# A transformer layer on eight cores: a new order of loads and projections, and five feed-forward groups started early for one part of the rows

**Profiler page.** The page is one execution under the profiler, slowest core; times in us unless marked ns, Lnnn a source line. Parts: engine busy times, 40 slices in busy tenths (PEclk is TensorE's granted clock), DMA queues, the critical chain, the costliest instruction groups (busy, mean ns, idle before and its releaser), DMA issues.

```text
span 472.2 us, 7431 instructions; the slowest of 8 cores (464.4 to 472.2 us)
## 1 busy us (share of the span) xinstructions
PE 350.6 (74%) x2663; PEld 192.3 (41%) x2698; DVE 205.4 (43%) x346; ACT 190.5 (40%) x344; POOL 104.2 (22%) x137
## 2 busy tenths in 40 slices
PE   0130735989888649969583647999999999599994
PEld 0120322545446324424232424555555656244441
DVE  1122101453426413333425384887777777222242
ACT  4320011776645404745562322655545554131211
POOL 7000120101227401110101010465454334100000
PEclk9999976998979959987987688999999999899998
DMA  8999999982999948951525057299997000001112
GB/s 168 198 188 164 180 282 201 166 217 64 173 203 175 165 87 129 169 95 35 86 46 94 1 86 182 45 152 157 172 174 151 1 2 0 0 29 62 46 45 89
DMA packets 19684, 55.24 MB, mean 117 GB/s; under 512 B 1824, under 2 KB 8384, under 8 KB 17728
## 3 DMA queue, kind: packets, MB, share of 16 engines
q0 software_dynamic: 12976, 39.97, 52.0%
q1 hardware_dynamic: 5808, 11.65, 8.0%
q10 hardware_dynamic: 864, 3.15, 1.9%
HBM read 88.94 MB, written 5.78 MB: 201 GB/s over the span
## 4 chain that ended last, share of the span: by engine, by line
PE 61%; DMA 17%; DVE 6%; issue 5%; ACT 5%; another core or an unknown queue 3%; POOL 2%; ACTq 0%; DVEq 0%; POOLq 0%
PE pp L658 24%; PE pp L733 12%; PE pp L486 11%; DMA wka<-w_a 10%; DMA wm<-w_mod 7%; PE pp L705 4%; PE pp L650 3%; PE pp L478 2%; PE pp L605 2%; DVE junk L933 1%; DVE ytmp L965 1%; ACT PT L856 1%; PE pp L533 1%; PE pp L586 1%
## 5 line engine op out<-in xcount | busy, mean ns | idle before, releaser
L658 PE MATMUL pp<-h2T,wu 128*128 128x260 bf16 (+1 forms) x690 | 116.3, 327 | 2.9 <-DVE h2T L1103 2.0
L658 PEld LDWEIGHTS pp<-h2T,wu 128*128 128x128 bf16 x704 | 68.7, 98 | 49.5 <-issue 4.2
L908 ACT ACTIVATE ta<-pp,cst_s 128x772 f32<-128x772 f32 x44 | 43.3, 991 | 49.9 <-PE pp L658 49.9
L733 PE MATMUL pp<-wd,aT 128*128 128x512 bf16 x259 | 58.4, 386 | 5.7 <-POOL aT L1216 5.4
L1216 POOL TENSOR_TENSOR aT<-ta,ta 128x772 bf16<-128x772 f32 x22 | 40.1, 1822 | 80.3 <-DVE ta L1111 58.1
L1108 DVE SCALAR_TENSOR_TENSOR ta<-pp,cst_s,ta 128x771 f32<-128x771 f32 x44 | 44.8, 1019 | 19.7 <-ACT ta L908 19.6
L856 ACT ACTIVATE PT<-pp 128x516 bf16<-128x516 f32 (+5 forms) x52 | 41.2, 810 | 27.4 <-PE pp L570 15.4
L478 PE MATMUL pp<-identb,xn 128*128 128x128 bf16 x128 | 13.0, 263 | 49.1 <-DVE xn L938 38.7
L1111 DVE SCALAR_TENSOR_TENSOR ta<-pp,cst_s,ta 128x771 f32<-128x771 f32 x44 | 44.9, 1021 | 4.6
L733 PEld LDWEIGHTS pp<-wd,aT 128*128 128x128 bf16 x264 | 26.1, 99 | 37.8 <-issue 7.8
L1193 POOL TENSOR_TENSOR sq<-OT 128x256 bf16<-128x256 f32 (+1 forms) x24 | 14.6, 609 | 108.1 <-DVE OT L1050 108.1
(11 more groups left out here) (179 smaller groups left out, 474.1 us busy)
## 6 DMA issues: line engine op xcount, KB each, us to landing
wm<-w_mod POOLq DMA_DIRECT2D x12, 1024.0 KB, 18.4
wu<-w_up POOLq DMA_DIRECT2D x22, 512.0 KB, 8.4
wd<-w_down POOLq DMA_DIRECT2D x11, 512.0 KB, 14.9
HB<-nabias POOLq DMA_DIRECT2D x4, 580.5 KB, 13.1
xP<-xp SPq DMA_DIRECT2D x4, 512.0 KB, 13.3
xws<-xw ACTq DMA_DIRECT2D x4, 512.0 KB, 16.9
Gbc<-gsc SPq DMA_DIRECT2D x2, 1024.0 KB, 9.6
wo<-w_out POOLq DMA_DIRECT2D x1, 2048.0 KB, 20.8
```

The costliest lines, as they stand in the source:

```text
L658: ins = pe.e.matmul(pu[:, lo:hi], lhsT=wu[g % NWU][:, kc, gv, :], rhs=h2T[:, kc, lo:hi], start=(kc == 0), stop=(kc == 7))
L733: ins = pe.e.matmul(pd[:, hf * 512:(hf + 1) * 512], lhsT=aT[:, g, c0:c0 + 128], rhs=wd[:, g, hf * 512:(hf + 1) * 512], start=(g == 0), sto ...
L908: act.e.activation(out=ta[g % 2][gv][:], in_=pp[UP_PP[u % 4]][:, 0:NH2], func=AF.Identity, bias=cbT[:, ch:ch + 1], scale=cwT[:, ch, 1:2]). ...
```

**Old kernel.**

| | before |
|---|---|
| median of 3 runs | 475.16 us (473.93 to 476.44) |
| profiled execution | 473.24 us, span of the slowest core 472.2 us |
| busy, share of span: PE, DVE, ACT, POOL | 74%, 43%, 40%, 22% |
| time on the chain that ended last: PE, DMA | 61%, 17% |
| prompts' attention with Sample's projections | about 104 to 187 us |
| own attention | about 187 to 255 us |
| feed-forward up, down | about 292 to 407, 407 to 472 us |

**Task.**

```python
h  = modulate(rmsnorm(x, g_mix_pre), sh1, sc1)
qa, ka, va, qb, kb, vb = project(h, w_in)           # Sample: qb, kb with rotary positions
oa, ob = attention of both head groups              # prompts: full; Sample: neighbourhood, window
x  = x + gt1 * rmsnorm(merge_heads(oa, ob) @ w_out, g_mix_post)
h  = modulate(rmsnorm(x, g_ffn_pre), sh2, sc2)
u  = h @ w_up                                       # 1024 -> 2 x 2816
u  = u[t-1]*cw[0] + u[t]*cw[1] + u[t+1]*cw[2] + cb  # along the rows of a sequence
x  = x + gt2 * rmsnorm((silu(gate) * val) @ w_down, g_ffn_post)
```

**Change tried.** Sample's rows are loaded on GpSimd's queue between `w_qa` and `w_va` (before: on ScalarE's queue, once `w_ka` was there). The stores of the prompts' keys and values wait for `w_va`; the gate constants and the halo rows are loaded later. `kaW` and `qaO` run ahead of the prompts' attention, `qb` inside it, and the other wide projections and modulation products have fixed places. The units' order is by halves of the heads. Ten units of the feed-forward part (groups 0 to 4) run early with the prompts' 512 columns (`uP`), six in own attention and four behind it; their 258 columns of Sample (`uO`) run later, between whole units (`uC`). The weights `w_up` are loaded two per head, the last bias tile takes a used buffer, and the down projection waits for each group's product when it comes to it. Memory is laid out anew for that.

```diff
-    wp = [("qaO", c) for c in range(4)] + [("kaW", c, g) for c in range(4) for g in range(2)]
-    ...
-    s += [("up", 0), ("h2",), ("ns", 15), ("t2", 4), ("up", 1), ("t2", 6), ("t2", 5), ("up", 2), ("m2O",)]
+    for c in range(4):
+        s += [("qa", c), ("KT", c), ("ns", 4 + c)]
+    s += [("tp", 4), ("ns", 8), ("tp", 5), ("ns", 9), ("tp", 6), ("tp", 7), ("tp", 8), ("tp", 9), ("mod", 1)]
+    s += [("kaW", c, g) for c in range(4) for g in range(2)] + [("qaO", c) for c in range(4)] + [("V", t) for t in range(4)]
+
+    s += weave(attn(0, NUP), {
+        0: [("vaW", 0)], 1: [("gt", 4), ("gt", 5)], 2: [("vaW", 1)], 3: [("qb", 0)], 4: [("qb", 1)], 5: [("cm", 8)],
+        6: [("qb", 2)], 7: [("qb", 3)], 8: [("vaW", 2)], 9: [("cm", 9), ("kbW", 0)], 10: [("kbW", 1), ("qbO", 0)],
+        11: [("cm", 6), ("qbO", 1)], 12: [("vaW", 3)], 13: [("vbW",), ("vx",)], 14: [("cm", 7), ("qbO", 2)], 15: [("vaW", 4)],
+        16: [("qbO", 3), ("wo", 0, 0)], 17: [("wo", 0, 1)], 18: [("vaW", 5)]})
+    s += weave(attn(NUP, NUP + len(UNITS_O)), {
+        1: [("wo", 1, 0)], 2: [("wo", 1, 1)], 3: [("ns", 10)], 5: [("t2", 0)], 6: [("wo", 2, 0)], 7: [("wo", 2, 1)],
+        8: [("gt", 10)], 9: [("ns", 11)], 10: [("t2", 1), ("gt", 11)], 12: [("wo", 3, 0)], 13: [("wo", 3, 1)],
+        14: [("ns", 12)], 16: [("t2", 2)], 17: [("ns", 13)], 19: [("t2", 3)], 20: [("m2P",)], 22: [("uP", 0)], 26: [("uP", 1)],
+        30: [("uP", 2)], 34: [("uP", 3)], 37: [("uP", 4)], 38: [("uP", 5)]})
+    s += [("wh",), ("wo", 4, 0), ("wo", 4, 1), ("h1",), ("wo", 5, 0), ("wo", 5, 1), ("uP", 6), ("ns", 14), ("h2",), ("uP", 7), ("ns", 15)]
+    s += [("t2", 4), ("t2", 6), ("uP", 8), ("t2", 5), ("uP", 9), ("m2O",)]
+    for k in range(2 * NPAIR - 2 * LEAD):
+        s += [("uC", 2 * LEAD + k)] + ([("uO", k)] if k < 2 * LEAD else [])
+    s += [("dn", d, hf) for d in range(6) for hf in range(2)]
...
+        def up(st):
+            k, u = st
+            g, gv = u // 2, u % 2
...
+            if k == "uP":
+                for kc in range(8):
+                    ins = pe.e.matmul(two(ps[b]), lhsT=w[:, kc, gv, :], rhs=two(h2T[:, kc, 0:514])[:, :, 0:256], start=(kc == 0), stop=(kc == 7))
...
+        def down(st):
...
+            for g in range(NPAIR):
+                pe.wait_ge(pool_a, g)
+                if g < LEAD:
+                    pe.wait_ge(pool_a, ("O", g))
...
         load_w("qa", di["w_a"].ap()[1])
+        for t in range(6):
+            pool.e.dma_start(out=xO[:, t - 2, :] if t in (2, 3) else xws[t if t < 2 else t - 2][:],
+                             in_=di["xw"].ap()[t * 128:(t + 1) * 128, :]).then_inc(l_xw[t].h, l_xw[t].tick("in", 16))
         load_w("va", di["w_a"].ap()[2])
...
+                if st == ("K", 0):
+                    sp.wait_ge(l_w["va"], "all")
```

More of the change, by code:

```diff
@@ L95 @@
 UNITS_O = [(i, part) for i in PAIRS_O for part in (("c0", "c1", "b1", "b2") if i >= 4 else ("c0", "c1", "u1", "u2", "u3"))]
+UNITS_P = [(s, i) for h in range(2) for s in range(2) for i in range(4 * h, 4 * h + 4)]
 NUP = 16
+LEAD = 5
 def oa_segs(part):
@@ L112, in unit_of @@
 def unit_of(u):
-    return (u // 8, u % 8, None) if u < NUP else (2,) + UNITS_O[u - NUP]
+    return UNITS_P[u] + (None,) if u < NUP else (2,) + UNITS_O[u - NUP]
 def first_of_pair(u):
@@ L150, in attn, with weave @@
     return out
+def weave(steps, fill):
+    out = []
+    for k, st in enumerate(steps):
+        out += st + fill.pop(k, [])
+    assert not fill, fill
+    return out
 def schedule():
@@ L191, in schedule, with up_pair @@
+    s += weave(attn(NUP, NUP + len(UNITS_O)), {
[4 rows of a table added]
+    s += [("wh",), ("wo", 4, 0), ("wo", 4, 1), ("h1",), ("wo", 5, 0), ("wo", 5, 1), ("uP", 6), ("ns", 14), ("h2",), ("uP", 7), ("ns", 15)]
[3 more added lines that the diff above has]
+    s += [("dn", d, hf) for d in range(6) for hf in range(2)]
     return s
 SCHED = schedule()
-UP_PP = [3, 0, 1, 2]
+def up_pair(u):
+    k = u - 2 * LEAD
+    return k % 3 if k < 2 * LEAD else (k - 2 * LEAD) % 4
@@ L198, in bank_table @@
+DOWN_PP = [up_pair(40 + d % 4) for d in range(6)]
 def bank_table():
@@ L210, in bank_table @@
             tn += 1
-        elif k in ("K", "kv", "qa", "V", "qb"):
+        elif k in ("K", "kv", "qa", "V") or k in ("kaW", "qaO") and sn == 0:
             b = (4 + pn % 4,)
@@ L224, in bank_table @@
         elif k == "wh":
-            b = (7,)
+            b = (5,)
         elif k == "t2" and st[1] >= 4:
-            b = (4,) if st[1] in (6, 5) else (5,)
-        elif k == "up":
-            b = (2 * UP_PP[st[1]],)
+            b = ({4: 4, 6: 0, 5: 1}[st[1]],)
+        elif k == "uC":
+            b = (2 * up_pair(st[1]), 2 * up_pair(st[1]) + 1)
+        elif k == "dn":
+            b = (2 * DOWN_PP[st[1]] + st[2],)
         else:
@@ L354, in emit @@
     OT = [a.take("OT%d" % i, [128, 4, NO], F32) for i in range(2)]
-    v_lo = a.pos
-    OTnP = a.take("OTnP", [128, 8, 512], BF16)
     rt_lo = a.pos
@@ L362, in emit @@
     rg = a.take("rg", [128, NO], F32)
+    v_lo = a.pos
+    OTnP = a.take("OTnP", [128, 8, 512], BF16)
     wm_lo = a.pos
     wm = [a.take("wm%d" % i, [128, 8, 512], BF16) for i in range(2)]
+    a.pos += 704
     y_lo = a.pos
@@ L370, in emit @@
     junk = a.take("junk", [128, D], BF16)
-    k_ = Arena(nc, k_lo, v_lo)
+    k_ = Arena(nc, k_lo, rt_lo)
     stg_k = k_.take("stg_k", [128, 4, 512], F32)
-    v_ = Arena(nc, v_lo, rt_lo)
+    v_ = Arena(nc, v_lo, wm_lo)
     stg_v = v_.take("stg_v", [128, 4, 512], F32)
@@ L378, in emit @@
     rtmp = [rt_.take("rtmp%d" % i, [128, NO], F32) for i in range(4)]
-    bg_ = Arena(nc, y_lo, xn_lo)
+    bg_ = Arena(nc, y_lo + 4096, xn_lo)
     bg = [bg0, bg_.take("bg1", [128, 2, 2, 128], F32)]
     cmT = [bg_.take("cmT%d" % i, [128, 128], F32) for i in range(2)]
-    hal_ = Arena(nc, R2 + 23904, k_lo)
+    hb2_ = Arena(nc, wm_lo + 12416, y_lo)
+    HB2 = hb2_.take("HB2", [128, 2, HBW], BF16)
+    hal_ = Arena(nc, wm_lo + 12416, y_lo)
     yH = hal_.take("yH", [128, 256], F32)
@@ L385, in emit @@
     xnH = hal_.take("xnH", [128, 256], BF16)
-    rope_ = Arena(nc, xn_lo, R2 + 90880)
+    rope_ = Arena(nc, xn_lo, R2 + 91584)
     rope_q = rope_.take("rope_q", [128, 2, NO], F32)
     rope_k = rope_.take("rope_k", [128, 2, NKB], F32)
-    tail = R2 + 90880
+    tail = R2 + 91584
     p_ = Arena(nc, tail, tail + 18432)
@@ L400, in emit @@
     HB = [hb_.take("HB%d" % i, [128, 2, HBW], BF16) for i in range(2)]
-    hb4_ = Arena(nc, wm_lo, y_lo)
-    HB += [hb4_.take("HB%d" % i, [128, 2, HBW], BF16) for i in range(2, 4)]
+    HB = [HB[0], HB[1], HB2, HB[0]]
     h2_ = Arena(nc, tail + 9344, tail + 9344 + 12352)
@@ L406, in emit, with aT, two @@
     SWM = sw_.take("SWM", [128, SWW], BF16)
[L408 to L412, removed]
+    wd_ = Arena(nc, R2, v_lo)
+    wd = wd_.take("wd", [128, NPAIR, D], BF16)
+    taO = [[wd_.take("taO%d_%d" % (i, j), [128, NO], F32) for j in range(2)] for i in range(2)]
+    aTa_ = Arena(nc, v_lo, wm_lo)
+    aTa = aTa_.take("aTa", [128, LEAD, NH2], BF16)
+    ta_ = Arena(nc, wm_lo, wm_lo + 12416)
+    ta = [[ta_.take("ta%d_%d" % (i, j), [128, NH2], F32) for j in range(2)] for i in range(2)]
+    aTb_ = Arena(nc, wm_lo + 12416, tail + 9344)
+    aTb = aTb_.take("aTb", [128, NPAIR - LEAD, NH2], BF16)
+    fy_ = Arena(nc, wm_lo, wm_lo + 12416)
     fytmp = [fy_.take("fytmp%d" % i, [128, D], F32) for i in range(2)]
     fyjunk = [fy_.take("fyjunk%d" % i, [128, 512], BF16) for i in range(2)]
+    def aT(g):
+        return aTa[:, g, :] if g < LEAD else aTb[:, g - LEAD, :]
+    def two(x):
+        return x.rearrange("p (s n) -> p s n", s=2)
     cwT = cst[:, 0:132].rearrange("p (c t) -> p c t", t=3)
@@ L467, in bank_free @@
                     pe.wait_ge(act_y, "hln2")
+                elif k in ("uP", "uC", "uO"):
+                    pe.wait_ge(dve_ffn, ("taps", p))
+                elif k == "dn":
+                    pe.wait_ge(dve_y, ("yst", 7 + p[1]))
                 elif EV[p] == "act":
@@ L509, in project @@
                 cs = slice(st[1] * 128, (st[1] + 1) * 128)
-                first = [act_norm if kc % 2 else dve_norm for kc in range(8)] + ["hW"] if st == ("qaO", 0) else None
-                ins = contract(pb[:, 0:NO], lambda kc: w[:, kc, cs], lambda kc: hT_W[:, kc, 255:513], first)
+                if k == "qbO":
+                    pe.wait_ge(l_w["qb"], "all")
+                ins = contract(pb[:, 0:NO], lambda kc: w[:, kc, cs], lambda kc: hT_W[:, kc, 255:513])
             elif k == "kaW":
                 cs, g0 = slice(st[1] * 128, (st[1] + 1) * 128), 384 * st[2]
-                ins = contract(pb[:, 0:384], lambda kc: w_s["ka"][:, kc, cs], lambda kc: hT_W[:, kc, g0:g0 + 384])
+                first = [act_norm if kc % 2 else dve_norm for kc in range(8)] + ["hW"] if st == ("kaW", 0, 0) else None
+                ins = contract(pb[:, 0:384], lambda kc: w_s["ka"][:, kc, cs], lambda kc: hT_W[:, kc, g0:g0 + 384], first)
             elif k == "kbW":
@@ L562, in scores @@
```

(159 more changed lines are left out.)

24 lines of the change are left out of this document (7 added, 17 removed).

**Forecast.** TensorE was taken to wait for transfers in the first half and be the bound itself in the second. Terms 14 + 12 - 4 + 4 + 4.5 = 30 us off 475 gave 444 us, range 431 to 461.

**Effect.** The kernel now needs 1.5% more time.

| | before | changed |
|---|---|---|
| median | 475.8 us (4 runs, 473.9 to 476.5) | 483.75 us (4 runs; three between 480.3 and 484.0) |
| ratio, 95% interval | | 1.0149 (1.0083 to 1.0215) |
| profiled: span of the slowest core, busy PE, DVE, ACT | 472.2 us; 74%, 43%, 40% | 483.0 us; 75%, 44%, 43% |

What follows compares the result with a forecast made beforehand.

Steps and rivals of the forecast that it cites:

- serving softmax and taps in order: Own attention and the stretch behind it: 4 us charged for longer steps, as ScalarE and VectorE work in order.
- Early units hidden in TensorE's idle time: Feed-forward stage: seven more early units, 1.75 us each, leave it, 12 us gained; they go where TensorE is partly idle.
- New places of the output projection and the norms: Fourth prompt block's normalisation and modulation leave the stretch behind own attention for own attention: 4 us back.
- The front: Before own attention: earlier w_qa, held stores and more steps between modulation loads save 14 us of 25.5 us of waits.
- Behind own attention: After own attention: 12 us from early units, 4 us from the fourth block's norm and modulation, 4.5 us from the tail.
- The tail: Down projection: waiting group by group lets its first half row run during the 5.4 us wait, 4.5 us gained.
- The strongest way to the slower side: Sample's rows delay w_va; early units stretch stages by products and taps, 31 us lost against 16.5: 489 us; slower 0.04.

**Why the prediction was wrong.**

The forecast was 444 us; the kernel took 483.75 us, 1.5% slower than before instead of 6 to 7% faster.

**The main cause is ScalarE's table loads.** Running five feed-forward groups early puts the Silus of four of them between the Exp and Ln of softmax and the norms. Each of these brings a table load of 1283 ns and another one back: 12 loads instead of 4. With Identity in place of the five early Silus, and all else as changed, the kernel took 470.1 us, 13 us less, 2.1% below the kernel before. With the six units of own attention moved out but three Silus of a single column left at their places, it took 479.2 us (1.003 of the kernel before, timed beside it) where the same kernel without these took 469.8 (0.982). So the loads alone turn a gain of about 10 us into a loss of 5 to 8. They are the largest single part, about 13 of the 38 us between the forecast's gain of 30 and the measured loss of 8; the steps below hold the rest. The forecast charged 4 us for ScalarE and VectorE "serving softmax and taps in order" and counted no change of table, although the kernel before does all its Silus in one stretch and loads a table only twice after its start. The Trainium skill, "ScalarE: Activation LUTs", section "Table sets: the hidden batching unit", advises to batch activations by table set and lists one set that holds both Exp and Ln. This trace agrees on both: no load stands between Ln and Exp in softmax, and there is one at every change to or from Silu.

**Early units hidden in TensorE's idle time: wrong, also without the loads.** The forecast let 12 us leave the feed-forward stage, because TensorE was idle 16.5 us in own attention and 17 us behind it. With Identity in the gates, the kernel with six units in own attention took 470.1 us, and the one with Silu and these six behind own attention 469.8 us: in the first, own attention is 9.9 us longer and the rest 9.4 us shorter, and of the 9.4 a part is two table loads that only the second has there. The six products are 10.5 us at the forecast's own 1.75 each, and TensorE's busy time in own attention grew by 12 us (58.4 to 70.5 on core 1). So they ran nearly in series, with some 2 us hidden. The idle time of own attention is in good part waits for particular results (three waits on VectorE's norms, 9.7 to 10.6 us together, stay in all these kernels), and TensorE works its list in order, so a unit placed at another step does not fill them.

**New places of the output projection and the norms: priced on one side only.** The forecast took 4 us back behind own attention for the fourth prompt block's norm and charged own attention nothing for it. With the early units out, the output projection, norms and transposes at their new places cost own attention 6.6 us against the old places and return 3.0 behind it; the time is 469.8 against 467.4 us. On core 1 TensorE waits 4 us more there, and is busy 58.4 us against 56.1 with eight products fewer, at a granted clock of 0.79 against 0.90.

**The front: right mechanism, less than half the size.** Forecast 14 us; own attention begins 6.0 us earlier (5 to 6 in all six traces with this front). The wait on w_qa fell from 12.8 to 1.8 us as said, but Sample's six row blocks are now normalised and transposed ahead of the next product on the list, and TensorE waits 8.7 us for that; before, the transposes stood between the projections of V and the second queries. The wait on the modulation weights shrank by 2.7 us only.

**Behind own attention: 20.5 us forecast (12 + 4 + 4.5), 10.2 measured.** The loads take 5.8 of the difference, shown by the run with Identity (132.4 instead of 138.2 us). That leaves about 4.5 us. One place in the trace is of that size: unit 20 (the gate product of group 10) takes the PSUM pair that unit 19, the whole unit before it, has just left, as the rotation changes from three pairs to four there. TensorE waits 2.7 us, and its granted clock is 0.51 in the 3.5 us behind that (the level of 1.2 GHz), 1.00 again after them: eight products take 3.55 us instead of 1.89:

```profile
349.01 1.93 PE L697 MATMUL pp<-h2T,wu 128*128 128x260 bf16 x16
353.66 3.55 PE L692 MATMUL pp<-h2T,wu 128*128 128x512 bf16 x8 [2.72 <-DVE ta L1029]
357.03 1.07 PE L697 MATMUL pp<-h2T,wu 128*128 128x260 bf16 x8
```

Wait and lower clock together are about 4.4 us (2.7 and 1.7). No run took this collision away alone, so that it is the rest is argued and not shown.

**The tail: right.** The down projection now starts with the groups that are done; its wait for the last product fell from 5.4 to 0.9 us, the 4.5 us of the forecast.

The strongest way to the slower side that the forecast named (w_va delayed, every unit stretching its stage by products and taps) has one half of it, the units in series; no wait for w_va stands in TensorE's list, and the loads were in neither.

**What to carry to other kernels.**

Before moving work of one phase into another, list the activation functions of both: one Silu among Exp and Ln costs two table loads on the engine that softmax waits for, however small the tensor. Idle time of an in-order engine is room only at the step where it stands idle; ask of each gap which result ends it, and whether the new work is listed right there. When a transfer wait is taken away, look at which engine's chain is next in line, as the norms of the rows were here.

**What the hardware showed that was not expected.**

- A table load takes 1283 ns in every row, and a switch there and back costs more than its 2.6 us: three Silus of one column in own attention cost 9.4 us by the times on two chips (479.16 less 469.79) and 9.7 us by the stages' lengths in the traces (own attention and the part behind it), against 7.7 us for six loads. On core 1, TensorE's waits in own attention grew by 5.7 us, and its busy time, for the same 577 products, by 1.7 (58.4 to 60.1, granted clock 0.79 and 0.78); behind own attention the busy time grew by 1.6 (130.0 to 131.7, granted clock 0.95 and 0.93). So a part of the cost is products that ran longer.
- The Trainium skill, "ScalarE: Activation LUTs", section "What ACT_TABLE_LOAD costs", gives the same 1283 ns and adds about 1380 ns of drain per switch. In this trace the load begins 0.01 us after the operation before it has ended (247.88 + 0.78 against 248.67), and the next operation 0.02 us after the load, so the drain does not show as time of its own. With Silu the Exp behind an early gate started 4.03 us after the middle tap, with Identity 1.19 us: 2.84 us for two loads, 1.42 each. So here some 0.14 us of a switch is not the load itself, and the measurement decides.
- Identity needs no switch on either side of Silu or Exp: with Identity in the early gates only four loads were left, as many as in the kernel before.
